# Issue order on VectorE and ScalarE, place of the mixer's window transposes, and slots for the product weights in a pooling-mixer and squared-ReLU MLP kernel

## The edit

- Product weights have three slots in all groups; load q waits for product q-3, and each step's loads are of products two earlier than before.
- `turn_window` stands ahead of the step's first up tile on TensorE; `keep_turned` ahead of `activate` on ScalarE.
- VectorE evicts P7 ahead of `sum_w(P5)` in a step. At the boundary `split_h2` tiles 0 to 3 stand earlier, and `sum_a(P6)`, `split_w(P6)`, `sum_w(P4)` of the last step follow the first of them; ScalarE's order follows.
- The seven combining additions are single calls spread between evictions and splits. The final squares go in two halves; in the last group rows 0 and 1 go first.

```diff
 def weight_slot(q):
-    return q % W_SLOTS if q < CACHED else (3, 4, 2, 0, 1)[(q - CACHED) % (W_SLOTS + W_MORE)]
+    return q % W_SLOTS
 def slot_before(q):
-    if q < CACHED:
-        return q - W_SLOTS if q >= W_SLOTS else None
-    return q - W_SLOTS - W_MORE if q >= CACHED + W_MORE else None
+    return q - W_SLOTS if q >= W_SLOTS else None
...
# SyncE, step
                 store_w(q0 + 3)
-                load_w(q0 + 5)
+                load_w(q0 + 3)
...
                 store_w(q0 + 9)
-                load_w(q0 + 11)
+                load_w(q0 + 9)
# ScalarE, step
+                if windows:
+                    keep_turned(g + 1, w)
                 activate(4 * n)
                 split_wu(4 * n + 2)
-                if windows:
-                    keep_turned(g + 1, w)
# ScalarE, boundary
-                final_stats(g - 1)
+                final_stats(g - 1, 1)
                 activate(4 * n + 2)
                 split_wu(4 * n + 4)
+                final_stats(g - 1, 0)
# VectorE, step
                     split_a(q0 + P2)
+                    evict(q0 + P7)
                 sum_w(n, P5)
                 split_w(q0 + NP + P1)
-                if n > 0:
-                    evict(q0 + P7)
...
                 split_a(q0 + NP + P5)
-                sum_a(n, P6)
-                split_w(q0 + NP + P6)
-                sum_w(n, P4)
+                if not is_boundary(n + 1):
+                    sum_a(n, P6)
+                    split_w(q0 + NP + P6)
+                    sum_w(n, P4)
# VectorE, boundary
                 split_h2(g, 0)
                 split_h2(g, 1)
+                sum_a(n - 1, P6)
+                split_w(q0 + P6)
                 evict(q0 + P1)
+                split_h2(g, 2)
+                split_h2(g, 3)
                 split_a(q0 + P6)
                 sum_a(n - 1, P3)
+                sum_w(n - 1, P4)
                 split_w(q0 + P3)
-                split_h2(g, 2)
-                split_h2(g, 3)
...
# VectorE, end of the kernel
                 split_a(q0 + P7)
-            combine_first(LAST)
+            combine(LAST, 3)
+            split_a(q0 + P2)
+            combine(LAST, 4)
             evict(q0 + P4)
-            split_a(q0 + P2)
+            combine(LAST, 5)
             evict(q0 + P7)
-            combine_rest(LAST)
             evict(q0 + P2)
+            combine(LAST, 6)
+            combine(LAST, 7)
             finish(LAST)
# TensorE, step
-                up_tile(4 * n)
                 if windows:
                     turn_window(g + 1, w)
+                up_tile(4 * n)
```

More of the change, by code:

```diff
@@ L44 @@
 W_SLOTS = 3
-W_MORE = 2
 CACHED = PAIRS * NP
@@ L63 @@
 FIRST_OUTS = WINDOWS * TT
-END_ORDER = (2, 3, 0, 1)
 STATS_STEP = 2
@@ L70, with end_order @@
 SUM_STEPS = [sum(v + 2 for v in range(w)) for w in range(WINDOWS + 1)]
+def end_order(g):
+    return (0, 1, 2, 3) if g == LAST else (2, 3, 0, 1)
 def is_boundary(n):
@@ L146, in build @@
             pw_lo = rooms.enter_context(nc.sbuf_tensor("pw_lo", [P, WINDOWS * CT, WC], f32r))
-        with ExitStack() as rooms:
-            w_more = rooms.enter_context(nc.sbuf_tensor("w_more", [P, W_MORE, 2, 2, HALF], f32r))
         wd_raw = sb("wd_raw", [P, FP, D])
@@ L246, in w_operand @@
         def w_operand(q):
-            i = weight_slot(q)
-            return w_slot[:, i, :, :, :] if i < W_SLOTS else w_more[:, i - W_SLOTS, :, :, :]
+            return w_slot[:, weight_slot(q), :, :, :]
         def ring_pair(r):
@@ L270, in build @@
         w_stored = [sem(f"w_stored{i}") for i in range(W_SLOTS)]
-        w_in = [sem(f"w_in{i}") for i in range(W_SLOTS + W_MORE)]
+        w_in = [sem(f"w_in{i}") for i in range(W_SLOTS)]
         up_done = sem("up_done")
@@ L371, in load_w @@
                 before, i = slot_before(q), weight_slot(q)
[L372 to L375, removed]
+                sp.wait_ge(ring_full, TURN[before] + 1)
                 sp.wait_ge(w_stored[q % CACHED % W_SLOTS], 16 * (q % CACHED // W_SLOTS + 1))
-                if before is not None and before < CACHED:
+                if before < CACHED:
                     sp.wait_ge(w_stored[i], 16 * stores_of_slot(q))
@@ L403, in store @@
             def store(g):
-                for i, j in enumerate(END_ORDER):
+                for i, j in enumerate(end_order(g)):
                     sp.wait_ge(final_done, TT * g + i + 1)
@@ L444, in step @@
                 store_w(q0 + 3)
+                load_w(q0 + 3)
+                store_w(q0 + 4)
+                load_w(q0 + 4)
+                store_w(q0 + 5)
                 load_w(q0 + 5)
[L446 to L449, removed]
                 if 0 < n < PAIRS:
@@ L452, in step @@
                 store_w(q0 + 6)
-                load_w(q0 + 8)
+                load_w(q0 + 6)
                 if 0 < n < PAIRS:
@@ L456, in step @@
                 store_w(q0 + 7)
-                load_w(q0 + 9)
+                load_w(q0 + 7)
                 store_w(q0 + 8)
-                load_w(q0 + 10)
+                load_w(q0 + 8)
                 if mixes and WINDOW_STEP <= s < WINDOW_STEP + WINDOWS - 1:
@@ L586, in split_h2, with final_stats @@
                                      scale=g_mlp_c[:, d:d + 1]).then_inc(h2_hi_done, 1)
-            def final_stats(g):
-                q0 = NP * (PAIRS * (g + 1) - 1)
+            def final_stats(g, r):
                 squares = dt_hi[:, :, :]
-                for i, j in enumerate(END_ORDER):
+                if r == 0:
+                    act.wait_ge(combined, NP * g + 4)
+                    act.wait_ge(ring_read, TURN[NP * (PAIRS * (g + 1) - 1) + P2] + 1)
+                else:
                     act.wait_ge(combined, NP * (g + 1))
-                    if j < 2:
-                        act.wait_ge(ring_read, TURN[q0 + P2] + 1)
+                for j in (2 * r, 2 * r + 1):
+                    i = end_order(g).index(j)
                     if i > 0:
@@ L701, in boundary @@
                 g = n // PAIRS
[L702 to L706, removed]
+                split_h2(g, 0)
+                split_h2(g, 1)
+                split_a(q0 + P6)
+                split_h2(g, 2)
+                split_h2(g, 3)
+                split_w(q0 + P3)
+                split_h2(g, 4)
+                split_h2(g, 5)
+                split_a(q0 + P3)
+                split_w(q0 + P4)
+                split_a(q0 + P4)
+                split_h2(g, 6)
+                split_h2(g, 7)
+                split_w(q0 + P7)
+                split_a(q0 + P7)
+                split_w(q0 + P2)
                 activate(4 * n)
                 split_wu(4 * n + 2)
-                split_a(q0 + 6)
+                split_a(q0 + P2)
                 activate(4 * n + 1)
                 split_wu(4 * n + 3)
-                split_a(q0 + 7)
-                final_stats(g - 1)
+                split_a(q0 + NP + P1)
+                final_stats(g - 1, 1)
                 activate(4 * n + 2)
                 split_wu(4 * n + 4)
+                final_stats(g - 1, 0)
                 activate(4 * n + 3)
                 split_wu(4 * n + 5)
-                split_a(q0 + 8)
+                split_a(q0 + NP + P5)
             for n in range(STEPS):
@@ L726, in _ @@
                 split_a(NP * (STEPS - 1) + k)
-            final_stats(LAST)
+            final_stats(LAST, 0)
+            final_stats(LAST, 1)
         @block.vector
@@ L805, in evict @@
                 if s == PAIRS - 1 and k in (P7, P2):
-                    dve.wait_ge(combined, NP * g + {P2: 3, P7: 5}[k])
+                    dve.wait_ge(combined, NP * g + {P2: 1, P7: 5}[k])
                 dve.wait_ge(ring_full, r + 1)
@@ L820, in evict, with combine @@
                     nc.vector.tensor_tensor(dst, src, rest, ALU.add).then_inc(ring_read, 1)
-            def combine_first(g):
+            def combine(g, i):
                 q0 = NP * (PAIRS * (g + 1) - 1)
[L825 to L839, removed]
+                p1, p2, p3, p4, p5, p6, p7 = (product_sum(k) for k in (P1, P2, P3, P4, P5, P6, P7))
+                if i == 1:
+                    dve.wait_ge(ring_read, TURN[q0 + P1] + 1)
+                    nc.vector.tensor_tensor(p2, p2, p1, ALU.add).then_inc(combined, 1)
+                elif i == 2:
+                    dve.wait_ge(ring_read, TURN[q0 + P6] + 1)
+                    nc.vector.tensor_tensor(p6, p6, p1, ALU.add).then_inc(combined, 1)
+                elif i == 3:
+                    dve.wait_ge(ring_read, TURN[q0 + P3] + 1)
+                    nc.vector.tensor_tensor(p3, p3, p5, ALU.add).then_inc(combined, 1)
+                elif i == 4:
+                    dve.wait_ge(combined, NP * g + 3)
+                    nc.vector.tensor_tensor(p3, p3, p6, ALU.add).then_inc(combined, 1)
+                elif i == 5:
+                    dve.wait_ge(combined, NP * g + 2)
+                    nc.vector.tensor_tensor(p7, p7, p6, ALU.add).then_inc(combined, 1)
+                elif i == 6:
+                    dve.wait_ge(ring_read, TURN[q0 + P7] + 1)
```

(40 more changed lines are left out.)

## The computation

```python
def pool_mixer(h, w, scale):
    ...
    for g, win in enumerate((2, 4, 8, 16)):
        # d_g = centred mean of h over win rows, minus h, on channels 256 g ... 256 g + 255
        ...
    return einsum('bsgc,gce->bsge', d, w).reshape(B, S, D) * scale

h = rms_norm(x, norm_mix_g)
x = x + pool_mixer(h, pool_w, pool_scale)
a = relu(rms_norm(x, norm_mlp_g) @ w_up)
x = x + (a * a) @ w_down
return rms_norm(x, final_norm_g)
```

## Baseline

| | |
|---|---|
| median of 3 runs (range) | 1815.93 us (1815.53 to 1818.11) |
| the profiled execution, its span | 1816.2 us, 1814.4 us |
| TensorE busy | 1762.7 us, 97% |
| VectorE, ScalarE, GpSimd busy | 1128.0, 762.0, 143.2 us |
| chain that ended last | TensorE 84%, VectorE 8%, ScalarE 3%, DMA 2% |
| one matmul into `up_ps` (L1130), one eviction (L811), one `a_slot` low part (L752), one weight load (1024 KB) to landing | 390 ns, 1219 ns, 838 ns, 5.1 us |

### Profiler output for the unedited kernel

How to read it: one execution, slowest core, us unless ns; L and a number is a source line. 1 busy time by engine, 2 the same in 40 slices (tenths; PEclk the granted TensorE clock), 3 DMA queues, 4 the chain that set the end, 5 groups by cost and what they waited for, 6 DMA issues and landing times.

```text
span 1814.4 us, 20901 instructions
## 1 busy us (share of the span) xinstructions
PE 1762.7 (97%) x8118; PEld 1465.8 (81%) x8118; DVE 1128.0 (62%) x1178; ACT 762.0 (42%) x1186; POOL 143.2 (8%) x139
## 2 busy tenths in 40 slices
PE   7999999889999999999999999999999999999996
PEld 7888777777888888888888888888888878888885
DVE  5678787876545665764566647545566575545446
ACT  5556444464353334444433343443333543333232
POOL 3000111000001110000011200000112000000001
PEclk9999999999999999999999999999999999999998
DMA  7597666667866666667666666776665657666654
GB/s 260 214 348 283 234 237 234 242 258 266 312 236 223 224 224 213 242 241 292 221 223 223 224 222 220 264 282 222 222 221 210 240 185 278 239 225 236 240 199 161
DMA packets 80902, 432.67 MB, mean 238 GB/s; under 512 B 8860, under 2 KB 10780, under 8 KB 42916
## 3 DMA queue, kind: packets, MB, share of 16 engines
q1 hardware_dynamic: 57764, 347.44, 51.7%
q10 hardware_dynamic: 23040, 83.90, 13.4%
HBM read 360.00 MB, written 71.30 MB: 238 GB/s over the span
## 4 chain that ended last, share of the span: by engine, by line
PE 84%; DVE 8%; ACT 3%; DMA 2%; issue 2%; POOL 0%; ACTq 0%; SPq 0%; POOLq 0%; DVEq 0%
PE up_ps L1129 14%; PE up_ps L1131 14%; PE up_ps L1130 14%; PE ring_ps L1148 12%; PE ring_ps L1150 12%; PE ring_ps L1149 12%; DVE m_acc L811 2%; DVE w_slot L744 1%; DMA wd_raw<-w_down 1%; DVE a_slot L752 1%; DVE wu_lo L735 1%; PE ring_ps L1173 1%; ACT wu_hi L491 1%; ACT dt_hi L597 1%; PE ring_ps L1175 1%
## 5 line engine op out<-in xcount | busy, mean ns | idle before, releaser
L735 DVE TENSOR_TENSOR wu_lo<-wu_raw,wu_hi 128x1024 fp32r<-128x1024 f32 x158 | 201.6, 1276 | 587.4 <-ACT wu_hi L491 587.3
L1129 PE MATMUL up_ps<-h_hi,wu_hi 128*128 128x512 f32 x1280 | 501.6, 392 | 5.3 <-DVE wu_lo L735 4.5
L1130 PE MATMUL up_ps<-h_lo,wu_hi 128*128 128x512 f32 x1280 | 499.2, 390 | 0.0
L1131 PE MATMUL up_ps<-h_hi,wu_lo 128*128 128x512 f32 x1280 | 499.0, 390 | 0.0
L528 ACT ACTIVATE a_raw<-up_ps 128x512 f32<-128x512 f32 x160 | 95.3, 596 | 530.6 <-PE up_ps L1131 530.6
L811 DVE TENSOR_TENSOR m_acc<-ring_ps,m_acc 128x1024 f32<-128x1024 f32 x245 | 298.6, 1219 | 26.7 <-PE ring_ps L1150 26.1
L1148 PE MATMUL ring_ps<-w_slot,a_slot 128*128 128x512 f32 x760 | 298.7, 393 | 3.9 <-DVE a_slot L752 3.9
L1150 PE MATMUL ring_ps<-w_slot,a_slot 128*128 128x512 f32 x760 | 296.8, 391 | 0.0
L1149 PE MATMUL ring_ps<-w_slot,a_slot 128*128 128x512 f32 x760 | 296.7, 390 | 0.0
L1129 PEld LDWEIGHTS up_ps<-h_hi,wu_hi 128*128 128x128 f32 x1280 | 241.1, 188 | 56.5 <-DVE wu_lo L735 6.2
L1131 PEld LDWEIGHTS up_ps<-h_hi,wu_lo 128*128 128x128 f32 x1280 | 240.8, 188 | 50.5
(11 more groups left out here) (136 smaller groups left out, 1626.9 us busy)
## 6 DMA issues: line engine op xcount, KB each, us to landing
w_slot<-w_cache SPq DMA_DIRECT2D x134, 1024.0 KB, 5.1
w_more<-w_cache SPq DMA_DIRECT2D x90, 1024.0 KB, 5.0
wu_raw<-w_up ACTq DMA_DIRECT2D x160, 512.0 KB, 3.3
w_cache<-w_slot SPq DMA_DIRECT2D x56, 1024.0 KB, 4.9
wd_raw<-w_down SPq DMA_DIRECT2D x16, 1024.0 KB, 9.6
xr<-x SPq DMA_DIRECT2D x20, 512.0 KB, 7.5
out<-m_acc SPq DMA_DIRECT2D x20, 512.0 KB, 4.9
pw_slot<-pw_cache SPq DMA_DIRECT2D x16, 512.0 KB, 4.4
```

The source lines that it names most:

```text
L735: nc.vector.tensor_tensor(wu_lo[:, u % FT, :, :], wu_raw[:, u % FT, :, :], wu_hi[:, u % FT, :, :].bitcast(f32), ALU.subtract).then_inc(wu_ ...
L1129: nc.tensor.matmul(o, hi, h2_hi[:, d, :], start=(d == 0), stop=False)
L1130: nc.tensor.matmul(o, hi, h2_lo[:, d, :], start=False, stop=False)
L1131: last = nc.tensor.matmul(o, lo, h2_hi[:, d, :], start=False, stop=(d == DT - 1))
```

## A guess before measuring

The prediction took TensorE to bound the kernel, with only its idle time and the slow clock behind it to be won. Its terms summed as 12 + 3 + 5 + 3 - 1 = 22 us, so 1794 us, range 1786 to 1806.

## Measured

The edit saved 1.1% of the run time.

| | before | after |
|---|---|---|
| median (range) | 1816.18 us (1815.53 to 1818.11, 4 runs) | 1796.69 us (1795.11 to 1797.18, 4 runs) |
| ratio, 95% interval | | 0.9889 [0.9872, 0.9907] |
| profiled execution, its span | 1816.2, 1814.4 us | 1796.96, 1795.2 us |
| TensorE busy | 1762.7 us, 97% | 1758.6 us, 98% |

The kernel became 19.5 us (1.1%) faster. Lines of the page of the changed kernel: busy time by engine, then the chain that ended last; TensorE's share of that chain went from 84% to 90%. The last line is the reload of a product weight, with the time to landing.

A forecast was written before the change was run, and what follows sets the result against it.

The forecast's parts named there:

- First group: Steps before the first boundary: moving P7's eviction up saves 8 us of TensorE's idle time, the clock 4 us more.
- First boundary: First boundary: the 5.5 us h_lo wait shrinks, part returning at later transposes; 3 us gained, with the clock of 0.91.
- Later boundaries: Boundaries: split final squares and earlier split_h2 remove most of 3.7 us on h_lo and four 1.1 us wu_lo waits: 5 us.
- End: End of the kernel: the last eviction, and with it the final squares, comes about 3 us earlier; 3 us gained.
- Slots: Product weight reloads: three slots leave 10.9 us against a 5.1 us landing; only the last products are tight, 1 us lost.
- The strongest way to the other side: Later steps: one reload a step comes over 1 us late, 38 us over 32 steps, so 1832 us; slower 0.03.

## Review

### Why the prediction held in its sum, and where its terms were off

The forecast was 22 us less (1794 us, range 1786 to 1806); measured were 19.5 us less (1796.69 us, ratio 0.9889 [0.9872, 0.9907]). **Main cause: VectorE's order in the first group.** The eviction of P7 moved ahead of sum_w(P5) and a split_w. That one call, moved alone in the kernel before, gave 10.2 of the 19.5 us, and put back alone in the changed kernel it took 9.4 us away. The other half came from the four boundaries (11.3 us): with the boundary's old head they took 6.0 us more, with the four final squares in one piece 5.5 us more. The sum was right in part by luck: the first group and the end gave less than forecast, the boundaries more.

**First group: 12 us forecast, 9.5 us found.** The step was that the pooled halves share the product ring, so TensorE waits for P7's eviction behind two operations that it doesn't need. VectorE in the first window's step of the kernel before (start, duration, line; L764 is sum_w, L744 split_w, L811 an eviction), and TensorE's second pooled half there, with its idle time:

```profile
179.16 1.22 DVE L811 TENSOR_TENSOR m_acc<-ring_ps,m_acc 128x1024 f32<-128x1024 f32 x1
...
181.04 1.23 DVE L764 TENSOR_TENSOR t_sum<-wd_raw 128x1024 f32<-128x1024 f32 x1
182.19 1.22 DVE L744 TENSOR_TENSOR w_slot<-wd_raw,w_slot 128x1024 fp32r<-128x1024 f32 x1
183.32 1.22 DVE L811 TENSOR_TENSOR m_acc<-ring_ps,m_acc 128x1024 f32<-128x1024 f32 x1
...
184.59 0.38 PE L1173 MATMUL ring_ps<-pw_slot,dt_hi 128*128 128x256 f32 x1 [2.40 <-DVE m_acc L811]
```

P4's eviction starts at 179.16 and P7's only at 183.32, and TensorE goes on as soon as that one is done. The same place of the changed kernel (L822 is the eviction):

```profile
183.45 1.22 DVE L822 TENSOR_TENSOR m_acc<-ring_ps,m_acc 128x1024 f32<-128x1024 f32 x1
...
185.19 1.22 DVE L822 TENSOR_TENSOR m_acc<-ring_ps,m_acc 128x1024 f32<-128x1024 f32 x1
186.32 1.22 DVE L775 TENSOR_TENSOR t_sum<-wd_raw 128x1024 f32<-128x1024 f32 x1
```

The two evictions are now 1.74 us apart, and no wait follows. With this call alone the first group took 11.0 us less: close to the 12, and of the same parts (forecast 8 us of waits and 4 us of clock; the waits ahead of pooled halves fell from 12.7 to 5.1 us, and 3.4 us came with them). The whole change gave less, because it also puts the window transposes ahead of the first up tile, where their input can be late. ScalarE in the changed kernel, with what it waited for, and the transposes behind it:

```profile
147.89 1.05 ACT L503 CAST w_slot<-t_sum 128x1024 fp32r<-128x1024 f32 x1 [3.30 <-DVE t_sum L775]
148.84 1.70 ACT L543 ACTIVATE xw<-xr,rs_x 128x256 f32<-128x256 f32 x4
...
151.00 1.09 PE L1188 MATMUL mix_ps<-ident,xw 128*128 128x128 f32 x8 [1.73 <-ACT xw L543]
```

ScalarE waits for t_sum, which the earlier eviction has itself put back by one operation (1.1 of the 2.1 us by which it comes later after the first product), then makes xw, and TensorE stands idle 1.73 us. The forecast missed this wait. With the transposes back behind the up tile the first group took 2.1 us less (the kernel 1793.26 us, its interval overlapping that of the changed kernel); with five slots, the transposes early and the wait by chance absent, it took 1.6 us less. That part of the change brought nothing there: GpSimd's window sums wait for the halo transposes, which did not move, as the forecast said (read from the order of work and the trace, not tried). So the waits on P4's late eviction also stayed, as forecast, and grew a little: 1.7 and 4.0 us, against 1.3 and 3.5 us with the transposes late. In the changed kernel, during the last window's sums (GpSimd's three levels, 7.94 us):

```profile
303.22 2.13 DVE L763 TENSOR_TENSOR a_slot<-s_sum,a_slot 128x512 fp32r<-128x512 f32 x1
305.38 2.31 DVE L807 TENSOR_TENSOR s_sum<-a_raw 128x512 f32<-128x512 f32 x1
307.62 2.94 DVE L755 TENSOR_TENSOR w_slot<-t_sum,w_slot 128x1024 fp32r<-128x1024 f32 x1
310.48 3.42 DVE L746 TENSOR_TENSOR wu_lo<-wu_raw,wu_hi 128x1024 fp32r<-128x1024 f32 x1
...
304.88 7.94 POOL L340 TENSOR_TENSOR sums<-sums 128x1048 f32<-128x1048 f32 x3
```

The same operations take 0.68 and 1.22 us elsewhere. The four together cost 7.0 us more, and in the trace VectorE carries that lag to P4's eviction; no kernel was timed without it. The kernel before shows it too (3.42 us for the same split). The Trainium skill, "SBUF — State Buffer", section "Who interferes with whom", says that a tensor_tensor with both inputs in SBUF contends with GpSimd's reads; the trace agrees, with 3.42 us against 1.22 us for the same form.

**First boundary: 3 us forecast, confirmed in size.** The step was that split_h2 stood behind sum_a, split_w and sum_w, and that part of its wait would come back later. The wait fell from 5.5 to 2.9 us; with this order put back it was 5.3 us, and the stretch took 3.2 us more. The clock in that stretch rose from 0.91 to 0.96. But the rest of the wait did not come back at later transposes, as the forecast had it: it stayed ahead of the first ones (2.9 us), while the other two waits for h_lo there were 0.9 and 0.6 us, against 0.8 and 0.8 before.

**Later boundaries: 5 us forecast, 8 found.** The term was to cover the later waits for h_lo (3.7 us) and the four waits for wu_lo (4.5 us), one of which lies in the first boundary; 8 us is the 11.3 us of all boundaries less the 3.2 us above. The mechanism was right and the term too small. With the squares in one piece again the boundaries took 5.5 us more, with 4.4 us of waits for wu_lo; with the head put back the last three took 3.1 us more (50.76 against 49.73 us for one). The forecast took 5 of 8.2 us of waits. In the changed kernel about 6.6 us of them are gone, and each that went gave some 0.3 us more than its length. ScalarE at the last boundary before (L597 the fourth square, L528 activate; the weight's high part follows at 1490.11), and the tile that waited, with the matmul before it and the one behind:

```profile
1487.90 1.06 ACT L597 ACTIVATE dt_hi<-m_acc 128x1024 fp32r<-128x1024 f32 x1
...
1488.95 0.58 ACT L528 ACTIVATE a_raw<-up_ps 128x512 f32<-128x512 f32 x1
...
1490.93 0.39 PE L1131 MATMUL up_ps<-h_hi,wu_lo 128*128 128x512 f32 x1
1492.45 0.50 PE L1129 MATMUL up_ps<-h_hi,wu_hi 128*128 128x512 f32 x1 [1.13 <-DVE wu_lo L735]
1492.79 0.40 PE L1130 MATMUL up_ps<-h_lo,wu_hi 128*128 128x512 f32 x1
```

Matmuls of this form otherwise start 0.23 us apart. Here two starts lie 1.52 us apart and the next two 0.34 us, together 1.4 us more for an idle time of 1.13 us. That is not slow clock: the granted clock from 1490 to 1500 us was 1.00. The idle time is counted from a matmul's end, 0.39 us after its start, while the next would have started after 0.23 us.

Four squares of 1.06 us held back activate and the split behind it. In the changed kernel only two stand ahead of activate (L523) and of the split of the weight (L486); the other two start at 1471.51:

```profile
1469.42 0.58 ACT L523 ACTIVATE a_raw<-up_ps 128x512 f32<-128x512 f32 x1
...
1470.57 1.03 ACT L486 CAST wu_hi<-wu_raw 128x1024 fp32r<-128x1024 f32 x1
```

**End: 3 us forecast, 0.7 us found; this step failed.** It said that the final squares hang on the last eviction, and would come earlier with it. Before, they did not hang on it. VectorE (L839 the last addition, L811 P2's eviction) and ScalarE (L597 the first square) at the end of the kernel before:

```profile
1800.80 1.22 DVE L839 TENSOR_TENSOR m_acc<-m_acc 128x1024 f32<-128x1024 f32 x1
1803.01 1.22 DVE L811 TENSOR_TENSOR m_acc<-ring_ps,m_acc 128x1024 f32<-128x1024 f32 x1 [0.99 <-PE ring_ps L1150]
...
1802.06 1.06 ACT L597 ACTIVATE dt_hi<-m_acc 128x1024 fp32r<-128x1024 f32 x1 [9.40 <-DVE m_acc L839]
```

Rows 2 and 3 need only the last addition, so their squares began 0.95 us before P2's eviction did. The change squares rows 0 and 1 first, and these need that eviction. The order of rows and the order of additions were not tried apart. The changed kernel (L822 the evictions of P4 and of P2, the latter followed by the last two additions until 1784.43, L595 the first square, L1084 GpSimd's first step on it):

```profile
1776.35 1.22 DVE L822 TENSOR_TENSOR m_acc<-ring_ps,m_acc 128x1024 f32<-128x1024 f32 x1
...
1780.81 1.23 DVE L822 TENSOR_TENSOR m_acc<-ring_ps,m_acc 128x1024 f32<-128x1024 f32 x1 [0.84 <-PE ring_ps L1180]
...
1782.13 1.06 ACT L595 ACTIVATE dt_hi<-m_acc 128x1024 fp32r<-128x1024 f32 x1 [7.55 <-DVE m_acc L822]
...
1783.35 1.12 POOL L1084 TENSOR_TENSOR me_f<-ms_f,eps 128x1 f32<-128x1 f32 x1 [306.49 <-ACT dt_hi L595]
...
1777.72 0.47 PE L1178 MATMUL ring_ps<-w_slot,a_slot 128*128 128x512 f32 x1 [0.77 <-DVE m_acc L822]
```

Counted from P2 inside the last step, the last eviction came 3.7 us earlier (23.84 us after it instead of 27.55), but the squares only 1.4 us (25.16 instead of 26.60). From the first square to the end of the span it took 0.7 us longer (13.03 instead of 12.35), with GpSimd's first step beside the late additions at 1.12 us (before: 0.19 us). The rise beside the additions is read from the trace, not tried. The wait of 3.9 us for a_slot did go, and one of 0.8 us came: the ring has two pairs, and P2 needs P4's eviction, which now stands behind the additions. With the old order put back, and three slots kept, the end took 1.9 us more than in the changed kernel.

**Slots: 1 us of loss forecast, none found in the changed order.** With five slots again the stages that reload took the same within 0.1 us. The last products, back to back, were tight as the forecast said: one of them began 0.3 us late on its reload, which a later wait hid. In the old order of the end, with three slots, a reload of 5.9 us to landing held its product back by 0.7 us. The step that three slots leave 10.9 us between a slot's release and its next use, against a landing of 5.1 us (the median), held. The strongest way to the other side, a late reload in every step, did not occur: steps 33 to 39 took 277.44 us before and after.

The misses cancel: 9.5 + 11.3 + 0.7 = 21.5 us from the first product on, against 22. In the profiled runs 2.3 us of it are lost at the start, which varies from run to run in code that the change leaves alone.

### What to carry to other kernels

When an in-order engine feeds a full one, list what the full engine waits for and look at what stands ahead of it: here one call moved past two others of 1.2 us gave half the gain. Moving a consumer earlier pays only if all its producers are early too; the transposes put forward met an input that was late and fed an engine that waited for something else. And before counting a later chain as shorter, find which of its inputs comes last, in the old order and in the new.

### What the runs showed of the hardware

A wait of TensorE can cost much more than its length. Behind the idle 2.40 us at 184.59 in the kernel before, matmuls of the next up tile (start, duration):

```profile
186.64 0.63 PE L1129 MATMUL up_ps<-h_hi,wu_hi 128*128 128x512 f32 x1
187.06 0.63 PE L1130 MATMUL up_ps<-h_lo,wu_hi 128*128 128x512 f32 x1
...
189.05 0.39 PE L1129 MATMUL up_ps<-h_hi,wu_hi 128*128 128x512 f32 x1
189.28 0.39 PE L1130 MATMUL up_ps<-h_lo,wu_hi 128*128 128x512 f32 x1
```

They start 0.43 us apart, then 0.23 us apart: the lower and the upper of the clock's two levels, 1.2 and 2.4 GHz. The Trainium skill, "TensorE: Matmul & The Clock Gate", section "What's actually happening", names these two levels; the trace agrees. With P7's eviction late again, 6.6 us more of waits cost 12.3 us in the first group. Not every wait brings this on: behind the idle 1.73 us at 151.00 in the changed kernel the matmuls of the next up tile start 0.23 us apart, and with P7's eviction late again an idle time of 2.25 us at 233.73 was followed by no slow ones either. A wait of 1.1 us for wu_lo cost 1.4 us at each of the last three boundaries, at a granted clock of 1.00. The price of a wait is best read from a stage's length, not from the waits alone.
